# A hybrid diffusion trunk step in fp32: the rounded activations of the dense part start 192 bytes further into their buffer

### What does this kernel compute?

```python
def swiglu(h, w1, w3, w2):
    return (jax.nn.silu(h @ w1) * (h @ w3)) @ w2

def trunk(x, cvec, attend, ...):
    for l in range(DEPTH):                      # DEPTH = 2
        sh1, sc1, g1, sh2, sc2, g2 = adaln(cvec, ada_w[l], ada_b[l])
        h = rmsnorm(x, norm1_g[l]) * (1 + sc1) + sh1
        if l % 2 == 0:
            mix, kv = mixer_ab(h, w_in[i], conv_w[i], w_out[i], ...)
        else:
            mix = fourier_mix(h, fourier_w[i])
        x = x + g1 * mix
        h = rmsnorm(x, norm2_g[l]) * (1 + sc2) + sh2
        if l % 2 == 0:
            ff = swiglu(h, ffn_w1[i], ffn_w3[i], ffn_w2[i])      # 1024 -> 2816 -> 1024
        else:
            ff = moe(h, router_w[i], router_b[i], moe_w1[i], moe_w3[i], moe_w2[i])   # 1024 -> 3584 -> 1024, 8 experts
        x = x + g2 * ff
    return rmsnorm(x, final_g), kvs
```

### Which lines change?

The buffer `rnd` grows by 64 elements (256 bytes in each partition). The dense regions in it begin at element 48 instead of 0, and `ffn_r`, which shares the second half with `mix_r`, at 4144 instead of 4096; each lies 192 bytes further. The expert regions still begin at element 0.

```diff
+LINE = 64
+DENSE_AT, MOE_AT = 48, 0
...
-    rnd = sb("rnd", [P, 4 * KT * T], F32R)
+    rnd = sb("rnd", [P, 4 * KT * T + LINE], F32R)
...
-    free[0] = 0
+    free[0] = DENSE_AT
     h_r = [region(KT, T, of=rnd) for _ in range(2)]
     mix_r = [region(KT, T, of=rnd) for _ in range(2)]
-    free[0] = 2 * KT * T
+    free[0] = DENSE_AT + 2 * KT * T
     ffn_r = [region(2, 4, T, of=rnd) for _ in range(2)]
     f_r = h_r
-    free[0] = 0
+    free[0] = MOE_AT
     hg_r = [region(KT, SLOTS, of=rnd) for _ in range(2)]
     gt_r = [region(2, 4, SLOTS, of=rnd) for _ in range(2)]
```

### Where does the old version spend its time?

One profiled execution on the slowest core, in us unless ns is written; L12 is line 12 of the kernel. 1 busy time (PEld: TensorE's weight loads), 2 busy tenths in 40 slices (PEclk: granted clock), 3 DMA queues, 4 the chain that ended last, 5 costly groups with the idle time before them and its releaser, 6 DMA issues.

```text
span 1515.4 us, 21261 instructions
## 1 busy us (share of the span) xinstructions
PE 1476.0 (97%) x8171; PEld 1233.2 (81%) x8171; DVE 1140.7 (75%) x1026; ACT 901.2 (59%) x716; POOL 18.9 (1%) x36
## 2 busy tenths in 40 slices
PE   6998999999999999999999999999999999999998
PEld 4787699999586888888888888888888888888886
DVE  3658565553545788888888888888888888888886
ACT  2343343432224776777777777677777777766774
POOL 2000000000000000000000000000000000000000
PEclk9999999999998999999999999999999999999999
DMA  9893875554787899899899989989989999998990
GB/s 346 322 318 101 270 255 171 194 176 149 287 293 259 296 371 372 299 379 377 292 355 382 344 318 377 375 292 368 372 306 375 376 330 324 377 375 293 373 361 31
DMA packets 203392, 463.36 MB, mean 306 GB/s; under 512 B 7572, under 2 KB 48696, under 8 KB 197192
## 3 DMA queue, kind: packets, MB, share of 16 engines
q1 hardware_dynamic: 202552, 460.84, 84.0%
q0 software_dynamic: 784, 1.75, 0.4%
HBM read 460.98 MB, written 1.57 MB: 305 GB/s over the span
## 4 chain that ended last, share of the span: by engine, by line
PE 91%; DVE 4%; ACT 2%; issue 1%; DMA 1%; SPq 0%; POOL 0%; DVEq 0%; ACTq 0%; POOLq 0%
PE ps L429 88%; PE ps L842 2%; ACT w_hi L1009 1%; DVE w_lo L1185 1%; DVE hT L1261 1%; DMA tok<-in_x_sample 1%; DVE rstd L1255 0%; PE ps L514 0%; DMA raw<-in_ffn_w 0%; PE ps L442 0%; ACT arena L1142 0%; DVE xT L1422 0%; ACT hT L1033 0%; DVE hT L1263 0%; DVE w_lo L1498 0%
## 5 line engine op out<-in xcount | busy, mean ns | idle before, releaser
L429 PE MATMUL ps<-w_hi,rnd 128*128 128x512 f32 x2720 | 862.8, 394 | 2.1 <-DVE rnd L1492 2.1
L1498 DVE TENSOR_TENSOR w_lo<-raw,w_hi 128x2048 fp32r<-128x2048 f32 x335 | 764.0, 2290 | 127.1 <-ACT w_hi L1099 126.3
L1099 ACT ACTIVATE w_hi<-raw 128x2048 fp32r<-128x2048 f32 x336 | 643.8, 1919 | 189.3 <-PE ps L429 189.3
L429 PEld LDWEIGHTS ps<-w_hi,rnd 128*128 128x128 f32 x2720 | 511.5, 188 | 112.2 <-issue 3.8
L429 PE MATMUL ps<-w_lo,rnd 128*128 128x512 f32 x1360 | 530.4, 390 | 0.0
L429 PE MATMUL ps<-rnd,w_hi 128*128 128x256 f32 x1632 | 298.1, 285 | 3.2 <-DVE rnd L1269 2.7
L429 PEld LDWEIGHTS ps<-w_lo,rnd 128*128 128x128 f32 x1360 | 256.1, 188 | 51.0
L429 PEld LDWEIGHTS ps<-rnd,w_hi 128*128 128x128 f32 x1632 | 253.9, 192 | 14.5 <-issue 10.6
L429 PE MATMUL ps<-rnd,w_lo 128*128 128x256 f32 x816 | 230.7, 283 | 0.0
L1185 DVE TENSOR_TENSOR w_lo<-raw,w_hi 128x2048 fp32r<-128x2048 f32 x53 | 121.3, 2291 | 108.7 <-ACT w_hi L1009 108.6
L1009 ACT ACTIVATE w_hi<-raw 128x2048 fp32r<-128x2048 f32 x53 | 101.1, 1910 | 141.2 <-PE ps L429 82.6
(11 more groups left out here) (125 smaller groups left out, 535.6 us busy)
## 6 DMA issues: line engine op xcount, KB each, us to landing
raw<-in_moe_w SPq DMA_DIRECT2D x336, 1024.0 KB, 6.7
raw<-in_ada_w SPq DMA_DIRECT2D x48, 1024.0 KB, 7.3
raw<-in_ffn_w SPq DMA_DIRECT2D x33, 1024.0 KB, 5.4
raw<-in_w_in SPq DMA_DIRECT2D x12, 1024.0 KB, 7.5
raw<-in_w_out SPq DMA_DIRECT2D x4, 1024.0 KB, 9.4
raw<-in_fourier_w SPq DMA_DIRECT2D x4, 1024.0 KB, 8.0
out<-tok SPq DMA_DIRECT2D x4, 256.0 KB, 2.1
arena<-dft_constants POOLq DMA_DIRECT2D x1, 640.0 KB, 4.0
```

The lines of the kernel that those rows point to most:

```text
L429: return pe.matmul(out, lhsT, rhs, start=first, stop=last, **kw)
L1099: act.activation(w_hi[:, slot, :], raw[:, m % RAW, :], ACT.Copy).then_inc(hi_done, 1)
L1498: dve.tensor_tensor(w_lo[:, slot, :], raw[:, m % RAW, :], w_hi[:, slot, :].bitcast(F32), ALU.subtract).then_inc(lo_done, 1)
```

### How fast was the old version?

| what | value |
|---|---|
| median of 3 runs | 1517.05 us (1512.4 to 1521.72) |
| profiled execution, its own time | 1517.19 us |
| profiled execution, span | 1515.4 us |
| PE, PEld busy | 1476.0 us (97%), 1233.2 us (81%) |
| DVE, ACT, POOL busy | 1140.7, 901.2, 18.9 us |
| HBM read | 460.98 MB, 305 GB/s over the span |
| chain that ended last | PE 91%, of it line 429 88% |

### Faster or slower?

Change in run time: -0.73%.

The kernel after the change takes 1506.84 us (median of 6 runs, 1502.22 to 1508.75), against 1518.32 us before (6 runs); the ratio is 0.9927, with a 95% interval of 0.9903 to 0.9951. It is 11.5 us faster, and the change carries no instruction with it: both traces hold 21261 instructions.

The account below looks back on a forecast made before the run. The prediction took TensorE as the bound where the change acts. Its sum had one term, 2448 matmuls times the start address's effect, taken as zero: time stays at 1517, most likely 1515 us, within 1498 to 1528.

Parts of the forecast that it names:

- its likeliest case: Whole kernel: nothing moves, time most likely 1515 us; chance 0.66 of staying within 1%.
- What bounds the dense part: Feed-forward part: TensorE is the bound, one unbroken run of 1162 matmuls in 140.23 us, 120.7 ns each.
- The step that failed: Dense matmuls: about 14 ns beyond 106.7 ns looks like uncovered weight loads, which stay put, so nothing comes back.
- the term: Dense matmuls, the sum's only part: 2448 matmuls times whatever the start address does to one; taken as zero.
- the other branch: Dense matmuls: excess comes from where moving reads begin relative to weights; at most 34 us back; good part, a fifth chance.
- That the experts stay as they are: Experts: their operands and the weights do not move, so the matmuls 512 columns wide stay as they are.
- The feared way to the other side: Dense matmuls: new start makes moving read clash with weight read; 10 ns more for each of 2448, ending near 1541 us.

### Why was the prediction right about the size and wrong about the cause?

The prediction gave 1515 us as the likeliest, 1498 to 1528 as the range, and a chance of 0.66 for a change within 1%. The measured 1506.84 us lies in the range and is 0.73% below before. But its likeliest case was that nothing moves, and a gain of 11.5 us was measured, clear of noise. The range held because it was wide, not because the gain was foreseen.

**What bounds the dense part: right.** In the dense SwiGLU one unbroken run of 1589 matmuls sets the time, before (191.70 us) and after (182.66 us).

**The step that failed: that the excess of about 14 ns of each matmul over the 106.7 ns of its 256 columns belongs to weight loads which the change does not touch, so that the term is zero.** The loads stayed where they were and still became shorter (median 192 to 188 ns), and the matmuls that run beside them follow one another at 112.8 ns in place of 119.6 (the 80 us from 220 to 300 us hold 709 in place of 669).

The main cause of the faster kernel is the distance in bytes from where the rounded weights begin to where the moving activations begin, counted within a pattern of 256 bytes. Before, it is a multiple of 256; after the change it is 192 more. What shows it:

- With weights and activations both 192 bytes further, so that the distance is as before, 669 matmuls fit in 80 us, as before, and the time was the same (ratio 1.0003, 0.9988 to 1.0017). The new address of the activations does nothing by itself.
- With the activations where they were and only the weights 64 bytes further, 709 fit in 80 us and the dense SwiGLU took 182.53 us, as after the change. 64 bytes less of distance and 192 more are the same step in a pattern of 256.
- With the activations 256 bytes further in place of 192, it was 669 again (one execution).
- With the activations where they were and only the weights 832 bytes further, which is the same step once more, one execution had 708 and another 681. So the distance lets the faster pace come about, but does not settle it alone.

How the distance acts is not shown. In the traces the weight load of the next matmul starts with the moving read of the present one, and that these two reads of TensorE hinder each other according to where they begin is the reading that fits best. It was not isolated: ScalarE and VectorE write and read the weights too. Against them speaks the trace of before, in which VectorE is busy for 54% and ScalarE for 37% of the 80 us, while the 816 matmuls on `w_lo` lasted 283 ns in the median and never more than 284. Which banks or ports lie behind it, no run shows.

The Trainium skill (SBUF — State Buffer, section "A bandwidth-pool intuition that's wrong (but worth ruling out)") gives TensorE a second, independent read port for weight loads. By that, moving one of the two operands would change nothing, as the prediction had it; the traces differ by 6.8 ns for each matmul, and the measurement decides.

**The size of the other branch: if the excess came from where the moving reads begin relative to the weights, up to 34 us would return, all of the excess of 14 ns in each of 2448 matmuls.** The cause named there is the one found, but the price was too high. About half returns: 6.8 ns of 14, which for 2448 matmuls would be 16.6 us. Measured were 11.5. The profiled executions show where the rest stayed:

- Dense SwiGLU: 9.0 us of some 10.8 (1584 x 6.8 ns). In the trace of after, the granted clock was at a mean of 0.83 from 195 to 205 us, near the start of the SwiGLU: 75 matmuls, where the next ten microseconds hold 91. By that count it cost about 1.8 us of this execution.
- Fourier projection: 1.2 us of 1.3 (192 x 6.8 ns).
- Mixer: almost nothing of 4.6 us (672 x 6.8 ns). From the first matmul on `rnd` (at 45.1 us before, 49.5 after) to the SwiGLU's unbroken run it took 144.7 us before and 144.5 after. There TensorE waits for others, and the granted clock was a little lower. A wait for weights in the chain, and the two stretches of the mixer, before and after:
```profile
161.13 5.46 DMA raw<-in_ffn_w
```
```profile
164.88 5.88 DMA raw<-in_ffn_w
```
```profile
38.00:114.00 76.00, 74.57 (x522) 58.97 (x515) 46.02 (x76) 28.64 (x39) 5.40 (x10) 0.98 0.91 318
114.00:190.00 76.00, 68.59 (x518) 55.76 (x517) 51.74 (x117) 27.71 (x49) 3.08 (x8) 1.00 0.56 188
```
```profile
38.00:114.00 76.00, 73.86 (x523) 58.70 (x520) 44.52 (x77) 26.27 (x36) 5.39 (x10) 0.93 0.90 314
114.00:190.00 76.00, 69.87 (x546) 57.94 (x545) 50.22 (x106) 26.64 (x43) 0.57 (x1) 0.98 0.50 170
```
The awaited transfer ends 121.5 us after the first matmul on `rnd` before and 121.3 after, no sooner for faster matmuls; and the clock was lower (0.93 in place of 0.98, 0.98 in place of 1.00). How much of the 4.6 us each of the two keeps was not separated.

The profiled executions differ by 8.4 us (1515.4 and 1507.0), less than the medians, for a reason that lies ahead of every matmul that the change touches: from 20 to 40 us the granted clock was 0.87 before and 0.69 after, and the first matmul on `rnd` came 4.4 us later. From that matmul to the first rounded product of the experts it took 465.9 us before and 453.1 after, 12.8 less. Of these, 10.4 are the three parts above; the other 2.4 lie between the Fourier projection and the experts, a stretch that took 44.3 to 48.0 us in the eight traces without regard to the distance.
```profile
20.00:40.00 20.00, 19.96 (x198) 12.01 (x197) 11.10 (x29) 3.04 (x3) 0.00 (x0) 0.87 1.03 402
```
```profile
20.00:40.00 20.00, 20.00 (x171) 12.60 (x170) 8.51 (x24) 2.33 (x2) 0.00 (x0) 0.69 1.04 402
```

**That the experts stay as they are: right, and it matters.** From their first rounded product to their last it is 975.3 us before and 975.1 after. They have the same two kinds of reads with the roles swapped, and the layout of before suits them better: with the weights 64 bytes further, which changes the distance in both parts, the dense SwiGLU gained 9.2 us and the experts lost 5.9, and the kernel as a whole took 1512.93 us. (That run also changed the distance from `raw` to the weights, so the experts' loss is not tied to the one distance as firmly as the dense gain.) Moving the dense activations alone keeps the gain without the loss.

**The feared way to the other side**, 10 ns more for each matmul and 1541 us, did not come: distances of 0, 128 and 192 bytes more than a multiple of 256 gave 119.6, 118.2 and 112.8 ns (80 us over 669, 677 and 709; the 128 in one execution), so the kernel before already stood at the slowest of those tried.

### What carries over to other kernels?

Where TensorE runs without a break on short moving operands and each matmul takes more than its columns, count the matmuls in a fixed stretch instead of reading busy shares, and try the distance in bytes between stationary and moving operand before taking the excess for a fixed cost. Shift one buffer at a time: here a pad that moved both left everything as it was. Where stages share buffers, try an offset for each: shifting the weights, which was better for 256 moving columns with the weights stationary, was worse for 512 columns with the roles swapped. And take more than one trace of a layout, since one layout showed two paces.

### What did the runs show of the hardware that was not expected?

- The pace of back-to-back fp32r matmuls of 256 columns depends on the distance between the two operands' addresses, and was the same again 256 bytes further: 119.6 ns at a multiple of 256, 112.8 at 192 more, 119.6 at 256 more.
- The pace is not settled by the layout alone. With the weights 832 bytes further the dense SwiGLU took 188.23 us in one execution and 181.26 in another, and in the first of them the Fourier part still ran at full pace (59.97 us). Each pace held on through the run: from 220 to 300 us 681 and 708 matmuls, from 300 to 360 us 512 and 531. What decides it stays open.
